# A chunked recurrence between large matmuls: five places a head instead of nine, outputs scaled by ScalarE, fixed PSUM banks

## The chip, the cores and the metric

The kernel runs on one core of one Trainium2 chip. The metric is the device time in microseconds of one execution, as the median of several. The core has four compute engines that run their own instruction streams and wait for each other by semaphores: TensorE (PE in the profile; PEld is its weight load), VectorE (DVE), ScalarE (ACT) and GpSimd (POOL). SyncE (SP) issues the DMAs that bring the weights.

## The reference, cut to what matters

Two transformer blocks are run one after the other on 512 tokens of width 1024. The change lies in the first block alone, in a gated linear recurrence (HGRN2) over 8 heads of width 128, computed in chunks of 64 tokens:

```python
h = rms_norm(h_res, norm_pre_w[l]) * (1.0 + scale) + shift
z = h @ w_in[l]                                   # 1024 -> 6144
u_pool, g_pool, q, f_pre, i_in, g_h = split(z)
pool_out = multiscale_pool(u_pool, ...) * silu(g_pool)
f = lb + (1.0 - lb) * sigmoid(f_pre); log_f = log(f); k = 1.0 - f
o = hgrn2_chunkwise(q, log_f, k, i_in)            # heads of 128
o = rms_norm(o, hgrn_norm_w[l]) * silu(g_h)
y = concatenate([pool_out, o]) @ w_out[l]

def step(state, xs):                              # one chunk of 64 tokens
    b = cumsum(lfc)
    o_inter = (qc * exp(b)) @ state
    decay = exp(where(causal, b[t] - b[s], -inf))
    attn = einsum('tk,sk,tsk->ts', qc, kc, decay)
    o_intra = attn @ vc
    new_state = exp(b_last) * state + (kc * exp(b_last - b)).T @ vc
    return new_state, o_inter + o_intra
```

The second block (attention, a convolution and a feed-forward network) is not touched.

## The kernel before, in words

Everything is float32 in accuracy. A large product is three matmuls of 128x512, of high and low parts (`mm3`): high by high, high by low, low by high. The weights come in blocks of 128 output columns, numbered `nb`. ScalarE makes the high part of a block (`WH`), VectorE the low part (`WL`), four blocks ahead. A block with 1024 input rows is 24 large matmuls of TensorE, and TensorE runs the blocks one after the other through the whole program.

The projection `h @ w_in` for the recurrence is blocks 0 to 31, four blocks a head (value, forget gate, query, output gate). While TensorE does the four blocks of head h+1, the recurrence of head h is slipped in between. A block has four ticks, one after every six large matmuls (`TK`); a head has 16 ticks. `heads_at` says which head has which step at a tick: head h has step s at tick 16h+s, so steps run from -8 to 22 and two heads overlap. Each engine's program has a function `hgrn(h, step)` that issues what that engine does at that step; the order on an engine is the order of ticks, and within a tick the earlier head comes first. VectorE and ScalarE end each block with the split of a later block (`after`), and VectorE has dot products for the modulation (`dots`) at fixed ticks. The last steps of head 7 stand in blocks 32 to 36, which belong to the pooling branch.

I call a **place** a point where TensorE leaves the large matmuls for the recurrence. Before the change a head has nine, by step of `pe_prog`'s `hgrn`:

- -6: four transposes turn the values (`vt`); ScalarE copies them back at its step -5
- -3: scores of level 0 (`sc` 0), 8 matmuls of 64x64
- 1, 3, 5: scores of levels 1 and 2, 3 and 4, 5 and 6, 16 matmuls of 64x32 each, in three PSUM pieces (`PIECE`)
- 6: four transposes of the keys (`kt`); ScalarE copies them to `KDT` at step 7
- 8: the output within the chunks (`o`, from the score matrix `AT`) and the chunk states (`kv`)
- 12: the output from the earlier states (`qs`), added to `o` in PSUM
- 17: the output is multiplied with a diagonal matrix `DG`, which turns and scales it (`dg`)

VectorE multiplies keys and queries by the decays of one more level at each of the steps -2 to 3 (`up`, levels 2 to 7); ScalarE copies halves of the result to `XR`/`UP` tiles, which the scores of that level read. VectorE then copies the masked scores into `AT` (`sc`, a COPY_PREDICATED per level), adds up the states (`SS`), and multiplies by norm weight and gate at the end. The norm of the output: ScalarE copies `o` to `XT` and squares it (step 13), VectorE scales and shifts the sums (14), GpSimd takes the power -0.5 (14), VectorE builds `DG` (15).

PSUM has eight banks. Four (`main`) take the large products; four (`aux`) take the recurrence's. `Banks.take` gives the next bank in turn, and TensorE then waits until the bank's last holder has been read:

```python
def take(self, name, at=None):
    i = self.n % len(self.bufs) if at is None else at
```

A matmul of two plain float32 operands stands in the trace as two records of TensorE, a transpose as one.

Of the kernel before, what the change touches and what calls it, by code (L numbers as in the profile page):

```python
# [368 lines left out]
def build_in(nc, ctx, A, out, consts, masks):  # L369
# [3 lines left out]
    S_ = Sems(nc, ctx)  # L373
# [284 lines left out]
    def pool_prog(e):  # L658
# [5 lines left out]
        def clear(h):  # L664
            g.wait_ge(*((S_.p_sm, ("qs", h - 1)) if h else (S_.v_h, ("h", 7))))
            g.memset(AT[:, :], 0.0).then_inc(S_.g_s, ("at0", h))
# [15 lines left out]
        def hgrn(h, step):  # L682
            Vb, Kb, Bb, Qb, Gb = head_bufs(h)
            if step == -7:
                for l in (2, 3, 4):
                    total(h, l)
            elif step == -6:
                for l in (5, 6, 7):
                    total(h, l)
            elif step == -5:  # L690
                clear(h)
            elif step == 14:
                sc = sct(h % 2)
                g.wait_ge(S_.v_s, ("st", h))
                power(sc[:, 4:8], sc[:, 0:4], 4, ("pow", h))
# [90 lines left out]
    def act_prog(e):  # L786
# [17 lines left out]
        def hgrn(h, step):  # L804
            Vb, Kb, Bb, Qb, Gb = head_bufs(h)
            if step == -5:
                a.wait_ge(S_.p_sm, ("vt", h))
                a.copy(Vb, aux.of(("vt", h))).then_inc(S_.a_ax, ("vt", h))
# [10 lines left out]
            elif step == 7:  # L819
# [4 lines left out]
            elif step == 13:  # L824
                a.wait_ge(S_.p_sm, ("qs", h))
                a.wait_ge(S_.v_h, ("h", 7))
                a.copy(XT[:, h, :], aux.of(("o", h)))
                for j in range(4):
                    op = a.act(XR[3][:, js(j)], aux.of(("o", h))[:, js(j)], ACTF.Square, acc=sct(h % 2)[:, 8 + j:9 + j])
                op.then_inc(S_.a_ax, ("o", h))  # L830
# [549 lines left out]
    def dve_prog(e):  # L1380
# [101 lines left out]
        def hgrn(h, step):  # L1482
# [46 lines left out]
            elif step in (2, 4, 6):  # L1529
                sc(step - 1)  # L1530
                sc(step)
            elif step == 9:
# [11 lines left out]
            elif step == 14:  # L1544
                v.wait_ge(S_.a_ax, ("o", h))
                v.ts(sct(h % 2)[:, 0:4], sct(h % 2)[:, 8:12], 1.0 / 128, EPS1, MUL, ADD).then_inc(S_.v_s, ("st", h))
            elif step == 15:
                v.wait_ge(S_.g_s, ("pow", h))
                if h:
                    v.wait_ge(S_.p_sm, ("dg", h - 1))  # L1550
                diag(DG, sct(h % 2)[:, 4:8], 4, ("dg", h))
            elif step == 18:
# [555 lines left out]
    def pe_prog(e):  # L2108
# [93 lines left out]
        def hgrn(h, step):  # L2202
# [12 lines left out]
            if step == -6:  # L2215
                bk = take_aux(("vt", h))
                pe.wait_ge(S_.a_ev, ("z", h, 0))
                for j in range(4):
                    op = pe.tr(bk[:, js(j)], Vb[:, js(j)], IDN[:, :])
                op.then_inc(S_.p_sm, ("vt", h))  # L2220
            elif step == -3:
                bk = take_aux(("sc", h, 0))
# [3 lines left out]
            elif step in (1, 3, 5):  # L2226
                bk = take_aux(("sc", h, PIECE[step]))
                pe.wait_ge(S_.a_s, ("xq", h, step + 1))
                sc(bk, step, 0, 32)
                sc(bk, step + 1, 256, 32).then_inc(S_.p_sm, ("sc", h, PIECE[step]))  # L2230
            elif step == 6:
                bk = take_aux(("kt", h))
# [4 lines left out]
            elif step == 8:  # L2237
                bk = take_aux(("o", h))
# [4 lines left out]
                kv = [take_aux((f"kv{i}", h)) for i in range(2)]  # L2243
# [5 lines left out]
            elif step == 12:  # L2249
# [6 lines left out]
            elif step == 17:  # L2256
                bk = take_aux(("dg", h))
                pe.wait_ge(S_.v_s, ("diag", ("dg", h)))
                pe.wait_ge(S_.a_ax, ("o", h))
                for j in range(4):  # L2260
                    op = pe.mm(bk[:, js(j)], XT[:, h, js(j)], DG[:, js(j)], True, True)
                op.then_inc(S_.p_sm, ("dg", h))
# [414 lines left out]
```

## Time and profile before

| | us |
|---|---|
| median of 3 runs (1146.54 to 1147.41) | 1146.6 |
| span of the profiled execution | 1145.4 |
| TensorE busy | 1103.3 (96%) |
| VectorE busy | 798.2 (70%) |
| ScalarE busy | 545.2 (48%) |
| GpSimd busy | 91.6 (8%) |

The span runs from the first to the last instruction; the median lies 1.2 us above it. A busy TensorE is not a TensorE at its peak: matmuls are pipelined, a large one is shown for 0.39 us and the next starts before it has ended. So what something costs TensorE is read from start to start. The recurrence lies between 57 and 320 us of the span.

### The profile page before, as it was taken

How to read it: one execution, taken by the hardware profiler on the slowest of the kernel's cores; microseconds unless marked ns; L12 is line 12 of the kernel's file. 1: busy time of each engine (PE TensorE's matmuls, PEld its weight loads, DVE VectorE, ACT ScalarE, POOL GpSimd, SP SyncE). 2: the span in 40 equal slices, each digit the busy share in tenths (PEclk: the TensorE clock that was granted, in tenths of full speed). 3: DMA queues.
4: the chain of work that ended last, by engine and by line, in shares of the span. 5: the costliest groups of instructions: out<-in, count | busy, mean ns of one | idle time of the engine just before them, and what ended most of it. 6: DMA issues, size and time to landing. Idle time of an engine off the chain costs nothing.

```text
span 1145.4 us, 15010 instructions
## 1 busy us (share of the span) xinstructions
PE 1103.3 (96%) x5979; PEld 895.4 (78%) x5979; DVE 798.2 (70%) x1317; ACT 545.2 (48%) x937; POOL 91.6 (8%) x115
## 2 busy tenths in 40 slices
PE   4899999999999999999999999999999999999996
PEld 3678888888888788897877766778888888888885
DVE  5776888877767775657888899685765655655246
ACT  3565556555433437583445675646444444431221
POOL 1020111111132100000100002000000000000001
PEclk9899999999999999999999999899999999999999
DMA  9643334334435564123110211122332322342301
GB/s 376 257 184 119 110 141 148 134 128 144 157 142 210 206 248 181 52 88 102 53 49 0 74 37 37 37 99 86 110 105 79 111 92 93 110 169 107 110 1 74
DMA packets 22509, 136.39 MB, mean 119 GB/s; under 512 B 2560, under 2 KB 2856, under 8 KB 8616
## 3 DMA queue, kind: packets, MB, share of 16 engines
q1 hardware_dynamic: 19936, 128.46, 31.0%
q10 hardware_dynamic: 2504, 6.98, 1.8%
q8 instruction: 47, 0.77, 0.3%
q14 instruction: 22, 0.18, 0.0%
HBM read 133.32 MB, written 2.12 MB: 118 GB/s over the span
## 4 chain that ended last, share of the span: by engine, by line
PE 82%; DVE 7%; ACT 6%; DMA 2%; POOL 2%; issue 1%; DVEq 0%; SPq 0%; ACTq 0%; POOLq 0%
PE PB L185 81%; ACT WH L199 2%; DVE WL L206 1%; POOL UPA L206 1%; DVE RAW L1406 1%; PE PB L193 1%; DMA RAW<-in_wstream 1%; DMA XL<-in_x 1%; ACT XR L197 1%; DVE XL L214 1%; DVE EARLY L1406 1%; ACT PTA L200 0%; ACT HH L199 0%; DVE UPA L214 0%; ACT XL L199 0%
## 5 line engine op out<-in xcount | busy, mean ns | idle before, releaser
L185 PE MATMUL PB<-HH,WH 128*128 128x512 f32 (+1 forms) x896 | 349.8, 390 | 11.2 <-DVE HL L206 6.8
L206 DVE TENSOR_TENSOR WL<-RAW,WH 128x1024 fp32r<-128x1024 f32 (+2 forms) x172 | 197.3, 1153 | 209.4 <-ACT WH L199 207.9
L185 PE MATMUL PB<-HH,WL 128*128 128x512 f32 (+1 forms) x896 | 340.4, 380 | 0.0
L185 PE MATMUL PB<-HL,WH 128*128 128x512 f32 (+1 forms) x896 | 340.4, 380 | 0.0
L199 ACT ACTIVATE WH<-RAW 128x1024 fp32r<-128x1024 f32 (+2 forms) x172 | 167.7, 980 | 245.3 <-PE PB L185 224.5
L185 PEld LDWEIGHTS PB<-HH,WH 128*128 128x128 f32 x896 | 169.3, 189 | 48.8 <-DVE HL L206 7.5
L185 PEld LDWEIGHTS PB<-HH,WL 128*128 128x128 f32 x896 | 169.4, 189 | 32.7
L185 PEld LDWEIGHTS PB<-HL,WH 128*128 128x128 f32 x896 | 169.7, 189 | 29.3 <-issue 0.2
L214 DVE SCALAR_TENSOR_TENSOR CV<-VP,PC,CV 128x512 f32<-128x512 f32 x120 | 88.0, 776 | 0.7
L185 PE MATMUL PB<-WH,AH 128*128 128x512 f32 x176 | 68.5, 389 | 0.0
L185 PE MATMUL PB<-WL,AH 128*128 128x512 f32 x176 | 68.5, 389 | 0.0
L185 PE MATMUL PB<-WH,AL 128*128 128x512 f32 x176 | 68.5, 389 | 0.0
L1406 DVE CUSTOM_DVE_ANT_0 RAW<-RAW,CR,PC 128x1024 f32<-128x1024 f32 x48 | 60.4, 1278 | 0.0
L185 PE MATMUL PB<-WH,HH 128*128 128x512 f32 x128 | 52.2, 408 | 0.3 <-DVE HL L206 0.3
L185 PE MATMUL PB<-WL,HH 128*128 128x512 f32 x128 | 50.9, 397 | 0.0
L185 PE MATMUL PB<-WH,HL 128*128 128x512 f32 x128 | 50.8, 397 | 0.0
L214 DVE SCALAR_TENSOR_TENSOR PTA<-PB,PC,PTA 128x511 f32<-128x511 f32 x66 | 49.2, 747 | 1.2
L185 PE MATMUL PB<-PTA,VG 128*128 128x512 f32 x96 | 49.5, 599 | 0.2 <-ACT PTA L200 0.2
L206 POOL TENSOR_TENSOR PX<-PX,NPOW 128x2 f32<-128x2 f32 (+2 forms) x7 | 6.6, 936 | 462.5 <-DVE PX L206 424.4
L237 DVE TENSOR_REDUCE PX<-PB 128x1 f32<-128x768 f32 x32 | 30.4, 953 | 11.8 <-PE PB L185 11.0
L199 ACT ACTIVATE AH<-PTA 128x512 fp32r<-128x512 f32 x22 | 13.9, 632 | 51.7 <-DVE PTA L206 51.7
L185 PEld LDWEIGHTS PB<-WL,AH 128*128 128x128 f32 x176 | 33.0, 188 | 6.9
(284 smaller groups left out, 1707.3 us busy)
## 6 DMA issues: line engine op xcount, KB each, us to landing
RAW<-in_wstream SPq DMA_DIRECT2D x101, 1024.0 KB, 4.9
EARLY<-in_wstream SPq DMA_DIRECT2D x7, 1024.0 KB, 15.1
RAW<-in_wstream SPq DMA_DIRECT2D x5, 768.0 KB, 4.5
RAW<-in_wstream SPq DMA_DIRECT2D x5, 512.0 KB, 3.4
XL<-in_x SPq DMA_DIRECT2D x2, 1024.0 KB, 8.4
HB<-in_x SPq DMA_DIRECT2D x2, 1024.0 KB, 7.1
out<-XL SPq DMA_DIRECT2D x8, 256.0 KB, 2.0
ROWS<-in_rows ACTq DMA_DIRECT2D x3, 512.0 KB, 7.7
```

Source lines behind the costliest of these rows:

```text
L185: return self.put(lambda e: e.matmul(o, l, r, start=start, stop=stop, skip_group_check=skip))
L193: return self.put(lambda e: e.transpose(o, i, idn))
L197: return self.put(lambda e: e.activation(o, i, f, bias=bias, scale=scale, accum_out=acc))
L199: return self.put(lambda e: e.activation(o, i, f))
L206: return self.put(lambda e: e.tensor_tensor(o, a, b, op))
L214: return self.put(lambda e: e.scalar_tensor_tensor(out=o, in0=a, scalar=s, in1=b, op0=o1, op1=o2))
L237: return self.put(lambda e: e.tensor_reduce(o, i, AX.X, ALU.max, negate=True))
L1406: v.put(lambda e: e.tensor_tensor_reduce(out=PROD if vec == "cc" else w, in0=w, in1=ROW[vec], scale=1.0, scalar=col(bias, j + i), op0=MUL, ...
```

## The change

Five places a head instead of nine. The three score pieces (levels 1 to 6) come in one run behind the key transposes, at step 5; the value transposes of the next head come ahead of `o` at step 9; `qs` is at step 13, the same tick as the next head's step -3; the output turn is at step 18. `qs` and `o` move by one step and VectorE's and ScalarE's steps with them. VectorE takes the six masked copies in one run at its step 6. ScalarE no longer copies `o`: it squares it (step 14) and, when GpSimd has the power (step 15), writes `o` times the power from PSUM to `XT` (step 16). VectorE builds no `DG`, and TensorE turns the scaled output with plain transposes. Each product of the recurrence has a bank of its own choice: `take_aux(..., 0)` to `3`.

```diff
@@ POOL hgrn
-            g.wait_ge(*((S_.p_sm, ("qs", h - 1)) if h else (S_.v_h, ("h", 7))))
+            g.wait_ge(*((S_.p_sm, ("kv", h - 1)) if h else (S_.v_h, ("h", 7))))
...
-            elif step == 14:
+            elif step == 15:
                 g.wait_ge(S_.v_s, ("st", h))
                 power(sc[:, 4:8], sc[:, 0:4], 4, ("pow", h))
@@ ACT hgrn
-            elif step == 13:
+            elif step == 14:
                 a.wait_ge(S_.p_sm, ("qs", h))
-                a.wait_ge(S_.v_h, ("h", 7))
-                a.copy(XT[:, h, :], aux.of(("o", h)))
                 for j in range(4):
                     op = a.act(XR[3][:, js(j)], aux.of(("o", h))[:, js(j)], ACTF.Square, acc=...)
+                op.then_inc(S_.a_s, ("osq", h))
+            elif step == 16:
+                a.wait_ge(S_.g_s, ("pow", h))
+                a.wait_ge(S_.v_h, ("h", 7))
+                for j in range(4):
+                    op = a.act(XT[:, h, js(j)], aux.of(("o", h))[:, js(j)], ACTF.Identity, scale=sct(h % 2)[:, 4 + j:5 + j])
                 op.then_inc(S_.a_ax, ("o", h))
@@ DVE hgrn
-            elif step in (2, 4, 6):
-                sc(step - 1)
-                sc(step)
-            elif step == 9:
+            elif step == 6:
+                for l in range(1, 7):
+                    sc(l)
+            elif step == 10:
                 v.wait_ge(S_.p_sm, ("kv", h))
...
-            elif step == 14:
-                v.wait_ge(S_.a_ax, ("o", h))
+            elif step == 15:
+                v.wait_ge(S_.a_s, ("osq", h))
                 v.ts(sct(h % 2)[:, 0:4], sct(h % 2)[:, 8:12], 1.0 / 128, EPS1, MUL, ADD).then_inc(S_.v_s, ("st", h))
-            elif step == 15:
-                v.wait_ge(S_.g_s, ("pow", h))
-                if h:
-                    v.wait_ge(S_.p_sm, ("dg", h - 1))
-                diag(DG, sct(h % 2)[:, 4:8], 4, ("dg", h))
-            elif step == 18:
+            elif step == 19:
@@ PE hgrn
-            if step == -6:
-                bk = take_aux(("vt", h))
+            def turned_v(h):
+                bk = take_aux(("vt", h), 3)
...
+            if step == -7 and h == 0:
+                turned_v(0)
             elif step == -3:
-                bk = take_aux(("sc", h, 0))
+                bk = take_aux(("sc", h, 0), 3)
...
-            elif step in (1, 3, 5):
-                bk = take_aux(("sc", h, PIECE[step]))
-                pe.wait_ge(S_.a_s, ("xq", h, step + 1))
-                sc(bk, step, 0, 32)
-                sc(bk, step + 1, 256, 32).then_inc(S_.p_sm, ("sc", h, PIECE[step]))
-            elif step == 6:
-                bk = take_aux(("kt", h))
+            elif step == 5:
+                bk = take_aux(("kt", h), 0)
                 pe.wait_ge(S_.v_s, ("uk", h, 7))
                 for j in range(4):
                     op = pe.tr(bk[:, js(j)], Kb[:, js(j)], IDN[:, :])
                 op.then_inc(S_.p_sm, ("kt", h))
+                for l in (1, 3, 5):
+                    bk = take_aux(("sc", h, PIECE[l]), PIECE[l])
+                    pe.wait_ge(S_.a_s, ("xq", h, l + 1))
+                    sc(bk, l, 0, 32)
+                    sc(bk, l + 1, 256, 32).then_inc(S_.p_sm, ("sc", h, PIECE[l]))
-            elif step == 8:
-                bk = take_aux(("o", h))
+            elif step == 9:
+                if h < 7:
+                    turned_v(h + 1)
+                bk = take_aux(("o", h), 0)
...
-                kv = [take_aux((f"kv{i}", h)) for i in range(2)]
+                kv = [take_aux((f"kv{i}", h), 1 + i) for i in range(2)]
...
-            elif step == 12:
+            elif step == 13:
                 pe.wait_ge(S_.v_s, ("ss", h))
...
-            elif step == 17:
-                bk = take_aux(("dg", h))
-                pe.wait_ge(S_.v_s, ("diag", ("dg", h)))
+            elif step == 18:
+                bk = take_aux(("dg", h), 0)
                 pe.wait_ge(S_.a_ax, ("o", h))
                 for j in range(4):
-                    op = pe.mm(bk[:, js(j)], XT[:, h, js(j)], DG[:, js(j)], True, True)
+                    op = pe.tr(bk[:, js(j)], XT[:, h, js(j)], IDN[:, :])
                 op.then_inc(S_.p_sm, ("dg", h))
```

How the instructions then stand. TensorE around the key transposes of head 1, before the change (`PTA` and `UPA` hold the `XR` and `UP` tiles, `PB` the PSUM banks in pairs; the dots stand for large matmuls):

```order
L185 MATMUL PB2<-PTA 64x32 x8
L185 MATMUL PB2<-UPA 64x32 x8
...
L185 MATMUL PB3<-UPA 64x32 x16
...
L193 MATMUL PB3<-IDN,HB 128x128 x4
...
L185 MATMUL PB2<-HB,AT 128x128 x4
```

and with the change:

```order
L193 MATMUL PB2<-IDN,HB 128x128 x4
L185 MATMUL PB2<-PTA 64x32 x16
L185 MATMUL PB3<-PTA 64x32 x8
L185 MATMUL PB3<-UPA 64x32 x24
...
L193 MATMUL PB3<-IDN,HB 128x128 x4
L185 MATMUL PB2<-HB,AT 128x128 x4
```

The transposes and all 48 score matmuls are one run; the second row of transposes, ahead of the matmuls from `AT`, is that of the next head's values.

VectorE in the first block of head 1's steps 0 to 7, before (`HB` holds the keys, `Q0` the queries, `TOT` the decays, `AT` the scores, ISA a dot product):

```order
L214 SCALAR_TENSOR_TENSOR XL<-PB2,PC,HB 128x512 [waits p_sm]
L206 TENSOR_TENSOR HB<-HB,TOT 128x16x16 [waits a_s,v_s]
L206 TENSOR_TENSOR Q0<-Q0,TOT 128x16x16 [waits a_s]
L234 COPY_PREDICATED AT<-MK,PB3 128x256 [waits v_ax,p_sm]
L234 COPY_PREDICATED AT<-MK,PB3 128x128x2 [waits v_ax]
L206 TENSOR_TENSOR HB<-HB,TOT 128x8x32 [waits a_s,v_s]
L206 TENSOR_TENSOR Q0<-Q0,TOT 128x8x32 [waits a_s]
```

and with the change (the dots stand for a dot product, a split and another dot product):

```order
L206 TENSOR_TENSOR HB<-HB,TOT 128x16x16 [waits a_s,v_s]
L206 TENSOR_TENSOR Q0<-Q0,TOT 128x16x16 [waits a_s]
L214 SCALAR_TENSOR_TENSOR XL<-PB2,PC,HB 128x512 [waits p_sm]
L206 TENSOR_TENSOR HB<-HB,TOT 128x8x32 [waits a_s,v_s]
L206 TENSOR_TENSOR Q0<-Q0,TOT 128x8x32 [waits a_s]
...
L234 COPY_PREDICATED AT<-MK,PB2 128x256 [waits v_ax,p_sm]
L234 COPY_PREDICATED AT<-MK,PB2 128x128x2 [waits v_ax]
L234 COPY_PREDICATED AT<-MK,PB3 128x64x4 [waits v_ax,p_sm]
```

The last level of the keys (`128x8x32`) no longer has masked copies ahead of it.

ScalarE around the norm of head 0, before (`WH` is the high part of a weight block):

```order
L199 ACTIVATE XL<-PB3 128x512 [waits p_sm]
L197 ACTIVATE XR3,SCT<-PB3 128x128 x4
L199 ACTIVATE PTA<-HB 128x256 [waits a_s]
L199 ACTIVATE PTA<-E0 128x256 [waits v_s]
L199 ACTIVATE PTA<-HB 128x128x2 [waits v_s]
```

and with the change (the dots stand for two pairs of copies of keys and queries):

```order
L199 ACTIVATE PTA<-HB 128x256 [waits a_s]
L199 ACTIVATE PTA<-E0 128x256 [waits v_s]
L197 ACTIVATE XR3,SCT<-PB2 128x128 [waits p_sm]
L197 ACTIVATE XR3,SCT<-PB2 128x128 x3
...
L199 ACTIVATE WH3<-RAW1 128x1024 [waits p_blk]
L200 ACTIVATE XL<-PB2,SCT 128x128 [waits g_s]
L200 ACTIVATE XL<-PB2,SCT 128x128 x3
```

One copy of 128x512 ahead of the squares has become four scaled copies behind a block's split, with a wait for GpSimd.

## Rows read from the trace of the kernel before

**Rows 1.** The page: the chain that ended last, by engine.

```profile
PE 82%; DVE 7%; ACT 6%; DMA 2%; POOL 2%; issue 1%; DVEq 0%; SPq 0%; ACTq 0%; POOLq 0%
```

**Rows 2.** Windows: one head period; stretch, length, busy us by engine, clock, DMA.

```profile
157.48:189.46 31.98, 31.84 (x262) 25.84 (x261) 26.68 (x54) 17.66 (x36) 5.29 (x8) 1.00 0.38 133
```

**Rows 3.** Waits: TensorE's in 60:325, and one of PEld's in all; total, times, longest.

```profile
PE PB L185 <- ACT PTA L199: 2.5, 1, 2.5
PEld PB L185 <- ACT XR L197: 3.9, 7, 0.6
```

**Rows 4.** TensorE's timeline: one score place; start, duration, instruction, count of records.

```profile
165.10 0.39 PE L185 MATMUL PB<-HH,WL 128*128 128x512 f32 x1
165.42 0.66 PE L185 MATMUL PB<-PTA 128*64 128x32 f32 x16
165.90 0.64 PE L185 MATMUL PB<-UPA 128*64 128x32 f32 x16
166.47 0.50 PE L185 MATMUL PB<-HH,WH 128*128 128x512 f32 x1
166.81 0.39 PE L185 MATMUL PB<-HL,WH 128*128 128x512 f32 x1
```

**Rows 5.** The same timeline: the key transposes.

```profile
171.73 0.40 PE L185 MATMUL PB<-HH,WL 128*128 128x512 f32 x1
171.97 0.60 PE L193 MATMUL PB<-IDN,HB 128*128 128x128 f32 x4
172.32 0.48 PE L185 MATMUL PB<-HH,WH 128*128 128x512 f32 x1
```

**Rows 6.** The same: diagonal of head 7, alone between large matmuls.

```profile
318.56 0.39 PE L185 MATMUL PB<-HH,WL 128*128 128x512 f32 x1
319.59 0.48 PE L185 MATMUL PB<-HH,WH 128*128 128x512 f32 x1
```

**Rows 7.** The same: scores of level 0 of a later head.

```profile
185.67 0.39 PE L185 MATMUL PB<-HH,WL 128*128 128x512 f32 x1
186.20 0.69 PE L185 MATMUL PB<-HB 128*64 128x64 f32 x16
186.81 0.50 PE L185 MATMUL PB<-HH,WH 128*128 128x512 f32 x1
```

**Rows 8.** The same: around head 0's value transposes and level 0 scores, one place.

```profile
58.38 0.39 PE L185 MATMUL PB<-HH,WL 128*128 128x512 f32 x1
59.75 0.50 PE L185 MATMUL PB<-HH,WH 128*128 128x512 f32 x1
```

**Rows 9.** The same: large matmuls, late in a long run and on both sides of it.

```profile
157.01 0.39 PE L185 MATMUL PB<-HH,WH 128*128 128x512 f32 x1
160.18 0.39 PE L185 MATMUL PB<-HH,WL 128*128 128x512 f32 x1
162.45 0.50 PE L185 MATMUL PB<-HH,WH 128*128 128x512 f32 x1
```

**Rows 10.** VectorE's timeline, head 3: first product, a diagonal, last level of the keys.

```profile
154.93 0.43 DVE L206 TENSOR_TENSOR HB<-HB 128x256 f32<-128x256 f32 x1 [0.55 <-PE PB L185]
155.61 0.87 DVE L210 TENSOR_SCALAR DG<-IDN,SCT 128x128 f32<-128x128 f32 x4
165.61 0.45 DVE L206 TENSOR_TENSOR HB<-HB,TOT 128x256 f32<-128x256 f32 x1
```

**Rows 11.** Windows with the tile AT alone: VectorE's masked copies of six levels.

```profile
164.00:173.00 9.00, 0.00 (x0) 0.00 (x0) 3.20 (x6) 0.00 (x0) 0.00 (x0) 1.00 0.21 86
```

**Rows 12.** ScalarE's timeline: two scaled copies of 128x512.

```profile
177.00 1.52 ACT L200 ACTIVATE HB<-HB,PX 128x512 f32<-128x512 f32 x2
```

**Rows 13.** Windows: three stretches, with the granted clock ahead of the DMA columns.

```profile
65.10:68.40 3.30, 3.30 (x9) 2.53 (x10) 3.08 (x9) 1.87 (x6) 0.00 (x0) 0.50 1.02 427
720.90:723.80 2.90, 2.90 (x28) 2.90 (x27) 1.22 (x1) 2.72 (x4) 0.00 (x0) 1.00 0.00 0
723.90:730.60 6.70, 6.70 (x20) 5.44 (x20) 4.78 (x17) 3.27 (x5) 1.33 (x1) 0.50 0.01 2
```

More of the change, by code:

```diff
@@ L805, in hgrn @@
             Vb, Kb, Bb, Qb, Gb = head_bufs(h)
-            if step == -5:
+            if step == -6:
                 a.wait_ge(S_.p_sm, ("vt", h))
@@ L818, in hgrn @@
                 a.copy(Xv[:, :, half:blk], Qv[:, :, half:blk]).then_inc(S_.a_s, ("xq", h, l))
-            elif step == 7:
+            elif step == 6:
                 a.wait_ge(S_.p_sm, ("kt", h))
@@ L1528, in hgrn @@
                 sc(0)
-            elif step in (2, 4, 6):
-                sc(step - 1)
-                sc(step)
-            elif step == 9:
+            elif step == 6:
+                for l in range(1, 7):
+                    sc(l)
+            elif step == 10:
                 v.wait_ge(S_.p_sm, ("kv", h))
@@ L2213, in sc @@
                 return op
-            if step == -6:
-                bk = take_aux(("vt", h))
+            def turned_v(h):
+                bk = take_aux(("vt", h), 3)
                 pe.wait_ge(S_.a_ev, ("z", h, 0))
                 for j in range(4):
-                    op = pe.tr(bk[:, js(j)], Vb[:, js(j)], IDN[:, :])
+                    op = pe.tr(bk[:, js(j)], head_bufs(h)[0][:, js(j)], IDN[:, :])
                 op.then_inc(S_.p_sm, ("vt", h))
+            if step == -7 and h == 0:
+                turned_v(0)
             elif step == -3:
-                bk = take_aux(("sc", h, 0))
+                bk = take_aux(("sc", h, 0), 3)
                 pe.wait_ge(S_.a_s, ("k", h))
```

## The prediction

> **What bounds the kernel now.** I read the chain that ended last first: 82% of it is TensorE, no other engine has more than 7% [rows 1]. Then one head period of the recurrence, 157.48 to 189.46: TensorE is shown busy for 31.84 of 31.98 us, VectorE for 26.68 and ScalarE for 17.66 [rows 2]. Last the waits: between 60 and 325 us TensorE's matmuls wait once, 2.5 us for the scores' operands of head 0 [rows 3]. One more wait hides in the weight load: seven times, about 0.55 us each, PEld waits for ScalarE's squares [rows 3]; where, comes below. So this stage is paced by TensorE's issue, and what the change is worth is what it takes off TensorE's starts, as long as no new wait appears.
>
> A large matmul is shown for 0.39 us but the next starts about 0.23 us later. The cost of a place is therefore: start of the first large matmul behind it, minus start of the last ahead of it, minus 0.23, plus 0.10, because behind a place the second large matmul comes 0.34 instead of 0.23 after the first (166.47 to 166.81 [rows 4]; I use it for all).
>
> **The diagonal becomes transposes.** Diagonal alone: 318.56 to 319.59, 1.03, so 0.90 [rows 6]. Four transposes alone: 171.73 to 172.32, 0.59, so 0.46 [rows 5]. The new output transposes read `XT` instead of `HB`, otherwise they are the same instruction. Saved 0.44 a head, **3.5 us** for eight.
>
> The Trainium skill (TensorE: Matmul & The Clock Gate, Part 4: PE-mode transpose) says that a transpose takes about 275 ns in a kernel's context, most of it access latency. The trace shows the same 0.27 us as a duration, but the four follow each other by less than half of it: 0.59 us from large matmul to large matmul holds all four [rows 5]. By the page as a rate, four would cost 1.1 us, 0.2 more than the diagonal, and the sum below would lose 5 us; by the row they are cheaper than the diagonal.
>
> **Score pieces in one run.** A score place takes 165.10 to 166.47, 1.37 us, so 1.24; of it the first 16 records take 0.48 and the second 16 take 0.57 up to the next large matmul [rows 4]. So its fixed part is 0.09 ahead (0.32 instead of 0.23 to its first record), 0.09 at its end and 0.10 behind: 0.28. The change puts three such places together with no large matmul between, which saves the fixed part twice, 0.56 a head, **4.5 us**. Bounds: nothing, if a change of bank or tile inside a run costs what leaving it costs, or that much again if it costs more than nothing within the pairs; the row nearest to it is inside rows 4, where the step from the `PTA` scores to the `UPA` scores costs no gap, so I take all.
>
> **Transposes in front of other work save nothing.** Head 0's value transposes and level 0 scores stand in one place already: 58.38 to 59.75, 1.37, so 1.24 [rows 8]. Alone they are 0.46 [rows 5] and 1.14 less the wait of 0.21 below, so 0.80 [rows 7]: 1.26 together. So key transposes ahead of the scores, and value transposes ahead of `o`, are worth nothing, though two places go.
>
> **`qs` and the next head's level 0 in one tick, and its bank.** Both are runs of 64-column tiles, so the fixed 0.28 goes once. In rows 7 the first score record comes 0.53 after the last large matmul, not 0.32 as in rows 4: 0.21 too late. That is the hidden wait: the scores' bank was held by `o` of the head before, and ScalarE's squares have just ended. The change gives it bank 3, last held by the value transposes, which ScalarE read long before. 0.49 for each of seven heads, **3.4 us**. Below: 0.28 if the wait stays.
>
> **Fewer restarts.** Late in a long run large matmuls start 0.227 apart (14 steps, 157.01 to 160.18); the twelve behind a place take 2.65 us for 11 steps (162.45 to 165.10), 0.241 [rows 4, 9]. Of the difference of 0.15 us 0.10 is counted; I put the rest at 0.035 for each of 31 places that go (64 before, 33 after), **1.1 us**. Below: nothing.
>
> **Head 0's wait moves.** Its 2.5 us came at step 1. Now step 5 waits for the last level of head 0's keys, which VectorE reaches at about 68.5 us; I expect 2.2 us there, so **0.3 us** less.
>
> Sum: 3.5 + 4.5 + 3.4 + 1.1 + 0.3 = **12.8 us**. The span of 1145.4 becomes 1132.6, the median 1.2 us above it 1133.8.
>
> **What covers the rest.** *VectorE.* Head 3's step 0 block began on TensorE at about 157.69 (twelve large matmuls end at 160.18). The last level of the keys is at 165.61, 7.9 us later [rows 10]. The change takes the diagonals (0.87) and two of six masked copies (a third of 3.20 [rows 11]) from in front of it. Against that, `kv` comes 1.8 us later (one tick of 1.4 and the transposes), so `SS` and all behind it; VectorE's 5.3 idle us of a head [rows 2] take up more than half. So about 7 us after the block's start, and TensorE asks for it at step 5: 24 + 12 large matmuls and the output transposes, 8.7 us. Some 1.4 us remain. The six masked copies then take 3.2 us, and TensorE wants them four ticks, over 5 us, behind the scores. Behind these waits stand all large matmuls, so a late one costs in full. *ScalarE.* The norm's power was there when the diagonals began at 155.61 [rows 10], 2.1 us before the block; it moves by a tick and what stands in it, to about the block's start. Then come a split, a copy of 128x1024 that I put at no more than two scaled copies of 128x512, 1.5 us [rows 12], and the four new scaled copies of 128x128, which the trace doesn't show: above, four of 128x512 are 3.0 [rows 12]; below, a quarter of that, 0.8. I take 1.2, since the length is a quarter and some of a copy is fixed. TensorE asks for them after 18 large matmuls, 4.1 us: 1.4 us of cover, none at the upper bound. ScalarE's copy of `o` goes. *GpSimd* and the weight DMAs keep their places relative to the blocks. Moved waits for `qs` to `kv` come earlier, and cost nothing.
>
> **Rivals.**
> *The clock falls in every head (slower).* Behind 2.5 idle us and one score place the granted clock was 0.50, that is 1.2 instead of 2.4 GHz, in 65.10 to 68.40, with 9 large matmuls where 14.5 fit; and it fell again at 723.9, for 6.7 us, behind the convolution's sums, matmuls of one column each in which TensorE was shown busy throughout [rows 13]. The new run of small matmuls is about 3.5 us long; today's are 1 to 2. Each fall costs half its length: 1.6 us or 3.3 us. At 1.6 in each head the gain is gone (1146.6); at 3.3 the time is 1133.8 + 8 x 3.3 = 1160. It decides from 1.6 us a head on. Against it: 32 columns are not one, and the run has large matmuls close on both sides. The Trainium skill (TensorE: Matmul & The Clock Gate, What's actually happening) says that the slow clock is the default and that TensorE's recent activity lifts it. The trace agrees in so far as the clock fell both behind idle time and behind near-empty matmuls [rows 13]. Chance of slower 0.04, of no change 0.02.
> *A new wait each head.* TensorE waits 0.5 to 1 us for VectorE at step 5 or for ScalarE at step 18: 4 to 8 us back, 1138 to 1142. For: two covers of 1.4 us are thin. Against: VectorE idles 5.3 us a head, and its chain starts from TensorE's own level 0 scores, so it keeps step. 0.10.
> *One run saves nothing.* The fixed part sits at each change of bank: 4.5 us back, 1138.3. Against: rows 4 inside a place. 0.08.
> *The gain is handed back.* The pooling stage behind waits for weights or VectorE and takes the 12.8 us: 1145 to 1147. Against: the blocks' splits, dots and fetches are tied to TensorE's blocks. 0.02.
>
> **Numbers.** The forecast has 0.74: all terms about right, 1131 to 1136 (low: head 0 no longer lets the clock fall, 1.6, and 1 us of rounding; high: the restarts and half of the bank's wait missing). Between that and the rivals at 1138 the range reaches to 1138.5, which leaves out under 2 in 10. 0.2% is 2.3 us, about what a measurement of this kernel can tell from no change. Faster 0.93 (all but the clock and the gain handed back, and a rest), same 0.03, slower 0.04.
>
> **What would show it.** TensorE's head period at 30.3 us instead of 31.98. The output transposes at 0.59 between large matmuls. The run of transposes and scores at about 3.75 us between large matmuls (0.46 + 3 x 1.24 - 0.56 + 0.13). `qs` and level 0 together 0.49 shorter than apart, with no wait of PEld for the squares. One wait of about 2.2 us at head 0's transposes. Wrong would be: a granted clock of 0.50 anywhere in 90 to 300, a wait of TensorE for `HB` or `XL` in each head, or a pooling stage that grows.

## The result and the profile after

The changed kernel takes 1129.1 us in the median of 4 executions (1127.7 to 1131.3), the kernel before 1146.8 beside it (1146.5 to 1147.4): a ratio of 0.985, with a 95% interval of 0.984 to 0.987. The forecast was 1133.8, with a range from 1131 to 1138.5: the time lies below it. The sign, the mechanism in the steady heads and nearly all signs named were right; the gain was 17.7 us and not 12.8. Two executions met later, of 2825 us (the kernel before) and 2817 us (head 0 later), are slow ones and left out of the medians below.

The profiled execution took 1131.28 us, with a span of 1129.5. Its page, busy time and the chain that ended last:

```profile
PE 1089.3 (96%) x5947; PEld 890.6 (79%) x5947; DVE 793.4 (70%) x1285; ACT 547.2 (48%) x961; POOL 78.2 (7%) x115
...
PE 90%; DVE 5%; ACT 3%; DMA 1%; issue 1%; POOL 0%; DVEq 0%; SPq 0%; ACTq 0%; POOLq 0%
```

TensorE is 90% of the chain, where it was 82 [rows 1]. That share overstates what the waits gave: of the 15.9 us that the span lost, 14.0 are TensorE's busy time (1103.3 to 1089.3), and only 1.9 its idle time (42.1 to 40.2). To see where the time went, I number TensorE's large matmuls (512 or 256 columns) by their start, from 0; there are 4466 in both kernels, in the same order. Between two of them the kernels do the same products, but for small matmuls that moved over the edge. Windows from one such start to another in the kernel before; the columns are those of rows 2. They run from number 96 to 210 (head 0), from 210 to 786 (six head periods), from 786 to 882 (the end of head 7), from 882 to 2400 (the pooling stage and what follows it) and from 2400 to 3000 (around the convolution's sums):

```profile
57.16:99.98 42.82, 40.23 (x331) 32.35 (x332) 32.36 (x63) 26.25 (x51) 9.00 (x12) 0.96 0.45 168
99.98:291.88 191.90, 191.08 (x1562) 154.96 (x1561) 153.21 (x307) 107.04 (x212) 31.74 (x48) 1.00 0.38 135
291.88:321.05 29.17, 29.17 (x209) 23.88 (x208) 18.32 (x39) 10.81 (x23) 6.31 (x6) 1.00 0.29 107
321.05:655.92 334.87, 330.53 (x1593) 269.46 (x1592) 245.68 (x408) 169.38 (x308) 27.35 (x26) 1.00 0.33 118
655.92:803.16 147.24, 144.47 (x667) 110.32 (x665) 119.29 (x192) 87.08 (x153) 8.84 (x7) 0.98 0.18 62
```

The same stretches of the changed kernel, with one head period among them:

```profile
57.49:95.67 38.18, 36.10 (x294) 29.56 (x295) 29.95 (x56) 26.29 (x54) 7.16 (x13) 1.00 0.44 169
95.67:276.95 181.28, 181.28 (x1539) 152.25 (x1538) 148.98 (x283) 107.10 (x228) 20.61 (x48) 1.00 0.39 142
148.81:179.02 30.21, 30.21 (x258) 25.38 (x257) 25.93 (x50) 17.89 (x39) 3.44 (x8) 1.00 0.38 140
276.95:306.34 29.39, 29.39 (x239) 24.35 (x238) 19.60 (x37) 12.74 (x30) 7.43 (x7) 1.00 0.38 137
306.34:639.95 333.61, 330.29 (x1594) 269.85 (x1593) 246.07 (x408) 169.44 (x308) 25.98 (x25) 1.00 0.33 119
639.95:787.27 147.32, 144.54 (x667) 110.50 (x666) 119.37 (x192) 87.07 (x153) 8.82 (x7) 0.98 0.17 62
```

The difference of the two spans, 15.9 us, falls on these stretches:

| stretch | saved, us | by the prediction's sum |
|---|---|---|
| up to number 96 | -0.33 | 0 |
| 96 to 210 and 786 to 882 (heads 0 and 7) | 4.64 - 0.22 = 4.42 | 3.0 (the rest of 12.8) |
| 210 to 786 (six head periods) | 10.62 | 9.8 (6 x 1.63) |
| 882 to 2400 | 1.26 | 0 |
| 2400 to 3000, and behind it | -0.08 | 0 |

Each head period is 30.21 us, 1.77 shorter than in rows 2; the clock stays at 1.00 in all of it. In the traces TensorE leaves the large matmuls eight times in a head period of the kernel before and four times in the changed one, not nine and five: before, the diagonal stands in one place with the next head's first score piece (2.27 us, 160.18 to 162.45 [rows 9]), and now level 0 stands in one with `qs`. The prediction's 64 and 33 count them so. The new places, on TensorE's timeline:

```profile
155.51 0.39 PE L185 MATMUL PB<-HH,WL 128*128 128x512 f32 x1
155.75 0.60 PE L193 MATMUL PB<-IDN,XL 128*128 128x128 f32 x4
156.10 0.48 PE L185 MATMUL PB<-HH,WH 128*128 128x512 f32 x1
...
160.09 0.39 PE L185 MATMUL PB<-HH,WL 128*128 128x512 f32 x1
160.32 0.60 PE L193 MATMUL PB<-IDN,HB 128*128 128x128 f32 x4
160.85 1.59 PE L185 MATMUL PB<-PTA 128*64 128x32 f32 x48
162.27 1.57 PE L185 MATMUL PB<-UPA 128*64 128x32 f32 x48
163.77 0.50 PE L185 MATMUL PB<-HH,WH 128*128 128x512 f32 x1
...
177.22 0.39 PE L185 MATMUL PB<-HH,WL 128*128 128x512 f32 x1
177.54 0.98 PE L185 MATMUL PB<-SS,E 128*64 128x128 f32 x13
178.25 0.28 PE L185 MATMUL PB<-HB 128*64 128x64 f32 x2
178.35 0.27 PE L185 MATMUL PB<-SS,E 128*64 128x128 f32 x1
178.37 0.72 PE L185 MATMUL PB<-HB 128*64 128x64 f32 x14
179.02 0.50 PE L185 MATMUL PB<-HH,WH 128*128 128x512 f32 x1
```

The output transposes take 0.59 from large matmul to large matmul, where the diagonal took 1.03 [rows 6]. The key transposes and all scores take 3.68 (3.75 was forecast). `qs` (from `SS`) and level 0 (from `HB`) take 1.80, with no gap between them where rows 7 had one. TensorE's matmuls wait twice between 60 and 325 us, both times in head 0 (total, times, longest):

```profile
PE PB L193 <- DVE HB L206: 1.2, 1, 1.2
PE PB L185 <- ACT HB L199: 0.8, 1, 0.8
```

The first is the wait at the key transposes that was forecast at 2.2 us. The second was not forecast: head 0's level 0 scores wait for ScalarE to read the value transposes out of bank 3.

### The profile page after: what moved, and what is told of

It is laid out like the page before. It is cut to its first block, busy times and chain, and to the rows that moved or that the text cites. A ratio compares the mean times of both kernels' runs of the same rounds, so it can differ in the third digit from the quotient of the medians.

```text
span 1129.5 us, 14930 instructions
## 1 busy us (share of the span) xinstructions
PE 1089.3 (96%) x5947; PEld 890.6 (79%) x5947; DVE 793.4 (70%) x1285; ACT 547.2 (48%) x961; POOL 78.2 (7%) x115
## 4 chain that ended last, share of the span: by engine, by line
PE 90%; DVE 5%; ACT 3%; DMA 1%; issue 1%; POOL 0%; DVEq 0%; SPq 0%; ACTq 0%; POOLq 0%
PE PB L185 88%; PE PB L193 1%; ACT WH L199 1%; DMA XL<-in_x 1%; DVE WL L206 1%; DVE XL L214 1%; DVE EARLY L1410 1%; ACT PTA L200 0%; ACT HH L199 0%; DVE XL L218 0%; DVE HL L206 0%; DVE CV L214 0%; DVE RAW L1410 0%; ACT YG L197 0%; ACT HB L200 0%
## 5 line engine op out<-in xcount | busy, mean ns | idle before, releaser
L185 PE MATMUL PB<-HH,WH 128*128 128x512 f32 (+1 forms) x896 | 346.1, 386 | 11.1 <-DVE HL L206 6.8
L185 PEld LDWEIGHTS PB<-WH,AL 128*128 128x128 f32 x176 | 33.0, 188 | 6.9
```

Source lines behind the costliest of these rows:

```text
L185: return self.put(lambda e: e.matmul(o, l, r, start=start, stop=stop, skip_group_check=skip))
```

## The experiments

In each, the time is the median of its executions, and the times set against it were taken beside it on the same chip. For a price I read the trace's stretches and not the medians, because two things outside the recurrence differ from execution to execution by more than a place is worth (the last group below). So the medians of the three experiments that take a part out of the change lie 3.1, 2.8 and 1.9 us above the changed kernel beside them, where the stretches give 4.7, 3.3 and 2.6 for all heads.

### What a place costs

**Score pieces apart.** The changed kernel with

```
+            elif step in (1, 3) and h:
+                piece(step)
             elif step == 5:
                 ... key transposes ...
-                for l in (1, 3, 5):
-                    ... take the bank, wait, scores of l and l + 1 ...
+                for l in (5,) if h else (1, 3, 5):
+                    piece(l)
```

> The changed kernel with the first two score pieces of heads 1 to 7 back in places of their own, at steps 1 and 3; VectorE still copies all six levels at step 6, head 0 is as in the change. Theory (a place costs its fixed 0.28 us and a restart of 0.035): 2 x 7 x 0.315 = 4.4 us slower than the changed kernel, 1133.5. Rival (one run is worth more than that, since TensorE also keeps its operands' order): over 5.5 us slower, and then the prediction's sum was too small here. Second rival (the gain is VectorE's single run of copies and not TensorE's): under 2 us slower.

1134.0 us (1133.7 to 1134.9), against 1130.9 for the changed kernel beside it. Its window of six head periods:

```profile
96.36:281.68 185.32, 185.32 (x1540) 152.35 (x1538) 149.09 (x283) 108.64 (x229) 20.61 (x48) 1.00 0.38 139
```

4.04 us more than 181.28, 0.67 a head for two places and 4.7 for seven heads: the theory, a little above its 0.63. VectorE's single run of copies was left in, so the gain is TensorE's.

**Outputs turned by plain matmuls.** One line:

```
-                    op = pe.tr(bk[:, js(j)], XT[:, h, js(j)], IDN[:, :])
+                    op = pe.mm(bk[:, js(j)], XT[:, h, js(j)], IDN[:, :], True, True)
```

> The changed kernel with the outputs turned by plain matmuls with the identity in place of transposes; nothing else. Theory (the price is that of two passes against one): 0.44 us a head, 3.5 us slower, 1132.6, and the place 0.90 instead of 0.46 beyond a large matmul's step. Rival (the old diagonal's price was its wait for VectorE's diagonal matrix, not its passes): under 1 us slower.

1133.7 us (1132.7 to 1133.9). TensorE's timeline at one place, and the window of six head periods:

```profile
156.07 0.39 PE L185 MATMUL PB<-HH,WL 128*128 128x512 f32 x1
156.30 1.05 PE L185 MATMUL PB<-IDN,XL 128*128 128x128 f32 x8
157.10 0.48 PE L185 MATMUL PB<-HH,WH 128*128 128x512 f32 x1
```

```profile
95.85:279.61 183.76, 183.76 (x1564) 155.29 (x1562) 149.12 (x283) 107.37 (x228) 20.61 (x48) 1.00 0.39 140
```

The place takes 1.03 us, what the diagonal took [rows 6], in eight records instead of four. 2.48 us in six heads, 0.41 a head: the theory. The old price was that of two passes and not of VectorE's diagonal.

The Trainium skill (TensorE: Matmul & The Clock Gate, Part 4: PE-mode transpose) gives about 275 ns for one transpose. As a rate it would put four at 1.1 us and this experiment at no loss; the trace has 0.59 us for all four between large matmuls, and the loss.

**`qs` apart from level 0.** TensorE's `step == 13` is `step == 12` again.

> The changed kernel with the outputs of the earlier states back in a place of their own, one tick ahead of the next head's level 0 (step 12), banks as in the change. Theory (one fixed part of 0.28 us and one restart of 0.035 for each of 7 heads; the bank's wait stays gone): 2.2 us slower, 1131.3. Rival (the two runs cost the same apart, and the 0.49 us were the bank alone): under 0.8 us slower. A third way: VectorE's sum of the states comes too late for step 12 and TensorE waits for it, which the waits would show, and then it is over 3 us slower.

1132.8 us (1132.3 to 1133.9). TensorE waits for nothing between 75 and 325 us, so the third way is out. The window of six head periods:

```profile
96.18:279.70 183.52, 183.52 (x1539) 151.73 (x1538) 149.56 (x283) 107.74 (x228) 20.61 (x48) 1.00 0.39 141
```

2.24 us in six heads, 0.37 a head where 0.315 was expected: the theory, a little low.

**The bank alone, in the kernel before.**

```
-                bk = take_aux(("sc", h, 0))
+                bk = take_aux(("sc", h, 0), (aux.n + 3) % 4 if h else None)
```

> The kernel before, with one thing of the change: the level 0 scores of heads 1 to 7 take the bank of their own head's value transposes and not the one that holds the outputs of the head before. Theory: the scores' 0.21 us of hidden wait goes in 7 heads, 1.5 us faster than before, and the head period goes from 31.98 to 31.77. Rival: the wait is for something else (the squares themselves are late for nothing); then nothing changes, within 0.3 us.

1143.3 us (1142.9 to 1144.3), before 1146.3. The window of six head periods:

```profile
99.43:290.03 190.60, 190.60 (x1562) 154.98 (x1560) 153.37 (x307) 107.01 (x212) 31.74 (x48) 1.00 0.38 136
```

1.30 us less than 191.90, 0.22 a head: the hidden wait of rows 7 was the bank's. The medians differ by 3.0, twice that; from number 2400 to 3000 this execution took 145.69 instead of 147.24 us, which the last group explains.

So the four parts make 4.04, 2.48, 2.24 and 1.30, together 10.06 of the 10.62 us in six heads. If they add up, the remaining 0.09 a head is what joining the two places of transposes (keys ahead of the scores, values ahead of `o`) brought, less what parting the output turn from the first score piece cost; no run takes these two apart. The Trainium skill (TensorEngine Tiling (Array Packing), Key Properties) says that a change of the tiling mode drains TensorE. The traces agree in so far as leaving the large matmuls once more for 64-column tiles costs 0.34 us (two score places, 0.67) or 0.37 (`qs`), restart and all, while the remainder leaves little for full-width transposes; a drain itself no trace shows.

### Head 0: the waits and the clock

**Head 0's scores apart.** As the first experiment, for head 0 alone.

> The changed kernel with the first two score pieces of head 0 alone back in places of their own at steps 1 and 3. Theory: two places cost 0.68 us (as measured for the other heads), the wait of TensorE moves back in front of step 1 and is about 1.2 us longer, and behind it the clock falls to 0.50 for 3.4 us, which costs 1.6 us: 3.4 us slower in sum, most of it before 100 us. Rival: the clock's fall at 65 us has nothing to do with that wait; then the wait is there, the clock stays at 1.00, and it is under 2 us slower.

1131.7 us (1130.9 to 1133.1). TensorE's waits between 57 and 325 us:

```profile
PE PB L185 <- ACT PTA L199: 1.5, 1, 1.5
PE PB L185 <- ACT HB L199: 0.8, 1, 0.8
```

The way from 96 to 210 is 38.67 instead of 38.18 us, and the clock does not fall. My theory fell: I had forgotten that the 0.8 us at the bank come off the wait behind it, which is 1.5 and not 2.5. So this run does not say whether a wait of 2.5 us is what the clock falls behind.

**Head 0 later.** In TensorE's program level 0 of head 0 at step 1 instead of -3, its key transposes and scores at step 7 instead of 5, VectorE's masked copies and ScalarE's copy of the keys at 7. One of the four edits:

```
-            elif step == 5:
+            elif step == (5 if h else 7):
                 bk = take_aux(("kt", h), 0)
```

> The changed kernel with three steps of head 0 later: TensorE's level 0 scores at step 1, its key transposes and six score levels at step 7, and VectorE's and ScalarE's reading of them at step 7. Theory: the operands that TensorE waits for are ready about 0.2 us later than now, large matmuls fill the waits of 0.82 and 1.25 us, and 1.5 to 2 us are saved. Rival: VectorE is held up behind the later scores, TensorE waits at the output of head 0 or at head 1's scores, and less than 0.7 us is saved.

1130.9 us in three executions (1130.9 to 1131.6). The rival held: head 0 took 39.65 us instead of 38.18. TensorE's timeline at the next head's value transposes, then two windows:

```profile
78.77 0.66 PE L193 MATMUL PB<-IDN,HB 128*128 128x128 f32 x4 [2.35 <-DVE AT L234]
```

```profile
57.66:97.31 39.65, 37.30 (x295) 30.78 (x295) 29.85 (x56) 26.36 (x54) 7.38 (x13) 0.96 0.44 163
80.20:83.40 3.20, 3.20 (x19) 2.67 (x18) 0.83 (x3) 0.00 (x0) 1.96 (x7) 0.50 0.70 243
```

Both old waits are gone, but bank 3 is now free only when VectorE has copied the last scores, and TensorE waits 2.35 us there. Behind that wait the granted clock was 0.50 again, at a place where no other trace has it.

**VectorE's splits later, in the kernel before.** VectorE made the low parts of blocks 5, 6 and 7 ahead of head 0's steps (3.5 us at 58 us). Blocks 6 and 7 move behind block 4's ticks, where VectorE had been idle:

```
-        for n in (1, 2, 3):
-            split(NW + n)
+        split(NW + 1)
         for step in range(-8, 0):
             hgrn(0, step)
...
+                if nb == 4:
+                    split(6)
+                    split(7)
                 after(nb)
```

> The kernel before, with VectorE's splits of weight blocks 6 and 7 moved from in front of head 0's steps to the end of block 4, so that the operands that TensorE waits for are ready 2.4 us earlier. Theory (the clock falls at 65 us because of the 2.45 us of waiting ahead of it): the wait goes to about 0.1 us, the clock stays at 1.00 from 39 to 700 us, and large matmul 210 comes 3.9 us earlier relative to number 96 than in the kernel before (38.9 instead of 42.8 us); 1142 to 1143. Rival (the fall belongs to head 0's small matmuls whatever is waited for): the wait goes, the fall stays, and it is 2.3 us (40.5 instead of 42.8).

1142.7 us (1141.5 to 1143.0), before 1146.1. From 96 to 210:

```profile
56.54:95.72 39.18, 38.66 (x331) 31.21 (x331) 32.20 (x63) 26.06 (x51) 8.48 (x13) 1.00 0.48 185
```

39.2 us and a clock of 1.00: 3.64 less than 42.82. The wait went from 2.45 to 0.38, which is 2.07; the other 1.57 is the fall of the clock that did not come. The theory held in this trace; how sure the fall is without the edit, a run of the pooling stage shows below.

**The same in the changed kernel.** The same move, and level 0 of head 0 in bank 1 instead of 3.

> The changed kernel with the same move of VectorE's splits of blocks 6 and 7, and the level 0 scores of head 0 in bank 1, which nothing holds, in place of bank 3, which its value transposes have just filled. Theory: both waits of head 0, 0.82 and 1.25 us, go, and large matmul 210 comes 36.2 us behind number 96 instead of 38.2: 2.0 us faster than the changed kernel. Rival: the late splits hold up the fetches of the next weights or VectorE's first masked copies, TensorE waits elsewhere in 60 to 100 us, and under 1 us is saved.

1127.3 us (1126.4 to 1127.9), against 1129.6 (1127.9 to 1130.8) for the changed kernel beside it; the ratio to before is 0.984 (0.982 to 0.986), that of the changed kernel 0.986 (0.984 to 0.989). From 96 to 210:

```profile
57.67:93.86 36.19, 35.95 (x294) 29.54 (x295) 29.83 (x56) 26.05 (x54) 6.62 (x12) 1.00 0.50 179
```

2.0 us less than 38.18, as expected; both waits of head 0 are gone but for 0.2. By its median this version is faster than both kernels. Its interval overlaps that of the changed one, so against that kernel the gain rests on the stretch, which shows the 2.0 us by itself.

### The pooling stage

TensorE's waits of the kernel before, from 325 to 400 us; in the profile after neither is there:

```profile
PE PB L185 <- DVE WL L206: 0.6, 1, 0.6
PE PB L185 <- DVE HB L214: 0.6, 1, 0.6
```

VectorE's timeline ahead of them, at head 7's diagonal and the first pooled sum, in the kernel before and then in the changed one:

```profile
317.47 0.87 DVE L210 TENSOR_SCALAR DG<-IDN,SCT 128x128 f32<-128x128 f32 x4 [3.47 <-POOL SCT L206]
318.26 0.17 DVE L206 TENSOR_TENSOR UPA<-UPA,FAC 128x16 f32<-128x16 f32 x1
```

```profile
302.34 0.17 DVE L206 TENSOR_TENSOR UPA<-UPA,FAC 128x16 f32<-128x16 f32 x1 [1.38 <-POOL UPA L206]
```

Before, VectorE waits 3.47 us for GpSimd's power, which stands behind GpSimd's pooled sum, and comes to its own part of that sum (`FAC`) 2.79 us ahead of large matmul 882 (321.05). In the changed kernel it is 4.00 us ahead (306.34): it has gained 1.21 us on TensorE.

**VectorE waits again.** In the changed kernel, at step 15:

```
                 v.ts(sct(h % 2)[:, 0:4], ..., MUL, ADD).then_inc(S_.v_s, ("st", h))
+                if h == 7:
+                    v.wait_ge(S_.g_s, ("pow", h))
+                    diag(DG, sct(h % 2)[:, 4:8], 4, ("dg", h))
```

> The changed kernel, but behind the norm's sums of head 7 VectorE again waits for GpSimd's power and builds that head's diagonal matrix, which nothing reads. Theory: this wait of VectorE, 1.8 us ahead of the first pooled sums, is what sets the weight fetches of the pooling stage late in the kernel before; TensorE's two waits near 370 and 376 us come back, and the recurrence's end to large matmul 2400 takes 334.9 us instead of 333.6, 1.2 us slower. Rival: those waits come from transfers that land late in some executions; then this kernel is like the changed one in most executions, within 0.5 us.

1131.4 us (1130.6 to 1131.9). TensorE's waits from 300 to 385 us:

```profile
PE PB L193 <- ACT XL L200: 1.4, 1, 1.4
PE PB L185 <- DVE HB L214: 0.4, 1, 0.4
```

Not as expected. TensorE waits at once, 1.4 us at head 7's output transposes, because ScalarE comes to the scaled copies behind a pooled sum that it now gets late. From 786 to 882 is 1.63 us longer, from 882 to 2400 only 0.3. VectorE was held up, but TensorE with it: `FAC` comes at 304.31, 3.84 us ahead of large matmul 882, so that VectorE lost only 0.16 us on TensorE. The run does not decide.

**The pooled sum ahead of the diagonal, in the kernel before.** The same from the other side:

```
             elif step == 15:
+                if h == 7:
+                    tail(3, 0, (0,))
                 v.wait_ge(S_.g_s, ("pow", h))
...
             if nb == 35:
-                tail(3, 0)
+                tail(3, 0, (1,))
```

(`tail` is cut in two: its two instructions on the sum, and the split behind them.)

> The kernel before, with VectorE finishing the first pooled sum (two instructions, ready for it 1 us earlier) ahead of head 7's diagonal matrix and not behind it; the diagonal still waits for GpSimd's power and comes when it did. Theory: VectorE enters the pooling stage 1.21 us later relative to TensorE's large matmul 882 than in the changed kernel (2.79 against 4.00 us ahead of it), and that lag is what TensorE waits for at its 0.60 and 0.56 us near 385 and 391; with the sum 1.8 us earlier both waits go and the way from large matmul 882 to 2400 takes 333.6 us instead of 334.85: 1.2 us faster than before. Rival: the stage is longer in the kernel before for another reason (ScalarE's order, the fetches); then it stays at 334.8 with both waits.

1143.3 us (1142.5 to 1144.8), before 1146.5. Windows from 96 to 210, around head 0's scores, and from 882 to 2400:

```profile
57.50:98.74 41.24, 38.65 (x330) 31.21 (x331) 32.37 (x63) 26.25 (x51) 9.01 (x13) 1.00 0.48 175
64.00:70.00 6.00, 5.79 (x79) 4.87 (x80) 5.75 (x14) 4.02 (x10) 0.00 (x0) 1.00 0.82 344
319.82:652.93 333.11, 329.94 (x1592) 269.71 (x1591) 244.15 (x407) 169.38 (x308) 26.58 (x25) 1.00 0.33 119
```

333.11 instead of 334.87, and neither wait of TensorE is left. That is 1.76 us and not 1.2, because the sum came earlier than in the changed kernel:

```profile
315.26 0.17 DVE L206 TENSOR_TENSOR UPA<-UPA,FAC 128x16 f32<-128x16 f32 x1 [2.49 <-POOL UPA L206]
```

It stands 4.56 us ahead of large matmul 882 (319.82), 1.77 more than the 2.79 of the kernel before. The other traces lie on the same line: `FAC` 2.79 us ahead in all three with VectorE's old order there (the kernel before, the bank alone, the splits later) and 334.76 to 334.87 us; 3.84 to 4.01 ahead and 333.6 to 333.9 in the changed kernel and most of its variants; 4.46 ahead and 333.30 in the one with plain matmuls. Only the second trace of the changed kernel, below, lies off it. So the 1.26 us of the pooling stage came from VectorE's wait for the power of head 7, which the change gives to ScalarE.

The first two windows show something else. Up to there this is the kernel before, with its 2.46 us of waiting, but the clock did not fall behind it, and the way is 1.58 us shorter. The fall is not certain: three of four traces with a wait of 2.35 to 2.46 us in this stretch have it (the kernel before, the bank alone, head 0 later), this one has not, and none of the ten traces with waits of at most 1.5 us has. Three of the 17 executions of the kernel before beside this run took 1142.8 to 1143.1 us, at a mean clock of 0.993 or 0.994, and the others 1145.6 to 1147.1 at 0.990 to 0.992; those three have no trace, but the fall may be missing in them too.

### The same kernel again

> The changed kernel once more. Theory: of the 17.5 us, 14.7 are gone by the end of the recurrence, among them about 1.6 because the clock does not fall behind head 0's wait, and 1.2 more at two waits of the pooling stage; so a new profile shows again a clock of 1.00 from about 39 us to the end of the recurrence, and no wait of TensorE over 0.5 us for VectorE between 360 and 380. Rival: the clock's fall at 65 us and the two waits are chance of one execution, and come back in some executions of the changed kernel; then its times spread by 1.6 and by 1.2 us. Expected median 1129, 1127.5 to 1131.5.

> The changed kernel a third time, for one more trace. Theory: its times spread over 1127.7 to 1133.2 by two things that differ from execution to execution and not by the recurrence, which takes 181.28 us from large matmul 210 to 786 in each: the stretch at clock 0.50 behind the convolution's sums, 6.8 or 3.4 us long (1.6 us of time: 147.3 or 145.7 us from large matmul 2400 to 3000), and transfers of weights that land late in the pooling stage (2.8 us: 336.4 instead of 333.6 from 882 to 2400). Rival: the recurrence itself differs between executions.

The changed kernel gave 1130.9 us (1129.3 to 1133.2) the first time and 1129.6 (1127.9 to 1130.8) the second; over all twelve executions the median is 1129.6. The recurrence takes 181.28 us from 210 to 786 in all three traces, and head 0 keeps its clock. The rest varies. The second trace, from 882 to 2400:

```profile
305.54:641.97 336.43, 331.07 (x1595) 269.72 (x1593) 246.17 (x408) 169.24 (x308) 26.20 (x25) 1.00 0.33 118
```

The third trace, from 2400 to 3000 and around the convolution's sums:

```profile
639.87:783.91 144.04, 141.26 (x667) 107.87 (x665) 119.30 (x192) 87.06 (x153) 8.83 (x7) 1.00 0.17 63
700.00:720.00 20.00, 19.71 (x100) 15.88 (x99) 14.67 (x31) 13.05 (x17) 1.33 (x1) 1.00 0.16 53
```

In the second trace three weight transfers around 310 us took 7.6 us in the median (DMA issues, count, KB each, us to landing) where the first had 5.2, and the pooling stage lost 2.8 us:

```profile
RAW<-in_wstream SPq DMA_DIRECT2D x3, 1024.0 KB, 7.6
```

Here the first of the two expectations missed: TensorE waited for VectorE again, 0.83 us at 371.8 and 0.57 at 378.1, though VectorE had entered the stage as early as in the first trace (4.00 us ahead). ScalarE, which makes the high part that VectorE's split needs, had waited 6.9 us for weights just before 321 us, where the first trace has 4.1 us before 319. So such waits can also come from late transfers, as the rival had it, on top of VectorE's order.

In the third the clock did not fall behind the convolution's sums at all, and that stretch is 3.3 us shorter than in the first. In the traces of other variants it fell for 3.4 us instead of 6.8, and the stretch took 145.7. So the theory of the second text held, and the clock's stretch has a third case, none at all. This is probably also why the profiled execution, 1131.28, lies 2.2 us above the median of its four: it has the long fall, which is worth 3.3 us, and a mean clock of 0.992, where the other three have 0.994 and 0.995; of these there is no trace.

## Where the prediction's mechanism held, and where its sum failed

- **The diagonal becomes transposes**, 0.44 a head: 0.41 by the experiment. Right.
- **Score pieces in one run**, 0.56 and two restarts of 0.035: 0.67 instead of 0.63.
- **Transposes in front of other work save nothing**: the remainder is 0.09 a head, with the restarts of both and the parting of the output turn in it. About right, but not measured by itself.
- **`qs` and level 0, and its bank**, 0.28 + 0.21: 0.37 with its restart instead of 0.315, and 0.22. The bank's wait was sized right, the fixed part was 0.03 to 0.06 too small.
- **Fewer restarts**: they are inside the prices above. The six head periods came out 0.84 us better than the sum: a place of scores or of `qs` cost 0.02 to 0.06 us more than the 0.315 it had for one, and most of the rest lies in the remainder above.
- **Head 0's wait moves**, 0.3: 0.8 + 1.25 instead of 2.45, so 0.4. But I had said of bank 3 that ScalarE read the value transposes long before; that is true of heads 1 to 7, and head 0 waits 0.8 us for it.
- **The clock in head 0** is the first step that failed. I had the fall and its price, 1.6 us, and put it into the low bound only. It was gone in all three traces of the changed kernel, and two traces that differ up to there by the fall alone are 1.58 apart. That the shorter waits of head 0 keep the clock up is likely (three of four traces with the long wait have a fall there, none of the ten others), but not certain.
- **The gain handed back** is the second. I followed TensorE's waits only to the end of the recurrence and wrote that behind it everything is tied to TensorE's blocks. VectorE was not: it entered the pooling stage late, because of the power of the last head, and the change gave 1.26 us there, with the opposite sign of the rival.
- **What covers the rest.** VectorE writes the last level of the keys until 158.96 and TensorE reads it at 160.32: 1.36 us of cover, 1.4 was forecast. ScalarE's four scaled copies take 1.12 us (1.2) and end 1.8 us ahead of the transposes (1.4):

```profile
152.83 1.12 ACT L200 ACTIVATE XL<-PB,SCT 128x128 f32<-128x128 f32 x4
```

```profile
158.54 0.42 DVE L206 TENSOR_TENSOR HB<-HB,TOT 128x256 f32<-128x256 f32 x1
```

No rival came: no clock of 0.50 between 39 and 700 us, no wait in heads 1 to 7.

In the profiled execution 0.84, 1.4 at the two ends (the clock 1.58 of it, and small pieces of both signs) and 1.26 were not in the sum, and 0.4 us outside were lost: 15.9 instead of 12.8. The other 1.8 us up to the medians I put down to the variation of the last group, for which a range of 1 us of rounding on that side was too narrow. The step that failed is the sum's edge: the terms of the steady heads were together right within a tenth (10.62 against 9.8), and the two terms at the ends of the recurrence, the clock of head 0 (1.58) and VectorE's late entry into the pooling stage (1.26), were left at nothing.

## What to carry to other kernels

Price a place by what leaving the large matmuls costs: a run of narrow tiles paid about 0.35 us here each time it was entered, a run of full-width transposes far less by what was left over, so join the narrow ones first. When a wait of the engine that paces the kernel is moved or cut, put the clock behind it into the sum, and look at the last turn of the loop as closely as at the middle: what another engine waited for there is carried into the next stage. Where a place is worth less than the spread of the executions, read its price between two instructions that both kernels have.

## What was not expected of the hardware

- The same program had the granted clock at 0.50 behind the convolution's sums for 6.8 us, for 3.4 us in variants of it, or not at all (147.3, 145.7 and 144.0 us from number 2400 to 3000). Behind the same 2.46 us of waiting in head 0 it fell in one execution and not in another.
- Three transfers of 1024 KB took 5.2 us in one execution and 7.6 in another of the same kernel at the same place, and TensorE lost 2.8 us behind them; what held them up no trace shows.
